# Wider matmuls and another order of steps in the recurrence of a two-layer decoder trunk

## The chip, the cores and the metric

The kernel runs on one core of one Trainium2 chip. The metric is the device time of one execution in microseconds (us). The kernel before takes 1372.79 us, the median of three runs (1372.4 to 1373.98).

## The reference, cut to what matters

One inference step of two layers on 544 tokens of width 1024: 512 prompt tokens and 8 samples of 4 tokens. Layer 0 mixes with a short convolution and windowed attention, layer 1 with HGRN2, a gated linear recurrence over 8 heads; each layer ends in a convolutional feed-forward. The change lies in the recurrence:

```python
def mixer_c(xn, S0, w_in, lb, norm_g, w_out):
    q, f, i, g = jnp.split(xn @ w_in, ...)             # 8 heads of 128 each
    log_f = jnp.logaddexp(jnp.log(lb), jnp.log1p(-lb) + jax.nn.log_sigmoid(fl))
    k_in = (1.0 - lb) * jax.nn.sigmoid(-fl)
    o, S = gla_chunked(q, k_in, i, log_f, S0)
    o = rms_norm(o, norm_g) * jax.nn.silu(g)
    return o @ w_out, S

# one chunk of gla_chunked, G the running sum of log_f within it
A = jnp.einsum('bhtd,bhsd,bhtsd->bhts', qc, kc, exp(G_t - G_s) where s <= t)
o = jnp.einsum('bhts,bhse->bhte', A, vc) + jnp.einsum('bhtd,bhde->bhte', qc * jnp.exp(G), S)
S = jnp.exp(G_last)[..., None] * S + jnp.einsum('bhsd,bhse->bhde', kc * jnp.exp(G_last - G), vc)
```

## The kernel before, in words

Activations lie with features on the 128 partitions and tokens in the free dimension (`T` = 544). Each weight unit of 1024x128 is split into a high part (`w_hi`, a cast on ScalarE, L844) and a low part (`w_lo`, a subtraction on VectorE, L1299); a half unit is 4 blocks, each multiplied by TensorE in three passes over two halves of the tokens (24 matmuls of 128x272, L428).

In layer 1 the projection `in_c` runs head by head, four units a head (gate f, query, value, output gate), so eight half units t = 0 to 7. The order is written out by hand on each engine: `head(hd, prev, ...)` runs half t and then `hgrn_tick(t, prev, cur)`, in which the recurrence of the previous head (`prev`) is finished and that of the current one (`cur`) prepared. A loop runs heads 1 to 6, head 0 and head 7 are written out, and the last ticks of the last head lie among the first halves of the output projection. Engines meet by semaphores alone: a wait on one holds whatever stands behind it on that engine.

The attention-like matrix A of a chunk (`CH` = 128 tokens, 4 chunks) is built from five parts. The diagonal part covers blocks of 8 tokens, from `E1` (queries) and `E2` (keys); four levels with spans 64, 32, 16 and 8 cover pairs of neighbouring spans, from `lev[0]` to `lev[3]`, each of which holds scaled keys and scaled queries in turn. In each, VectorE subtracts a reference value of `G` (`kd_and_diag`, `level_ops`), ScalarE takes exponentials (L1236, L1242), VectorE and GpSimd multiply by queries and keys (`level_q`, `key_level`), TensorE multiplies (`levels`, which = 0 for the diagonal, 1 to 4 for the levels), and masked copies on VectorE (`take_level`) or plain copies on ScalarE (L1209, L1213) move the needed blocks into `AT`. The names in the views leave numbers out: `lev` is any of the four, `c_E` is E1 or E2.

TensorE's ticks for the previous head: tick 0 the diagonal part and the chunk states (L732); tick 1 levels 1 and 2; tick 2 levels 3 and 4; tick 3 the sample states' update from `vbd` (L748), the output from `AT` and `Sst`, and the samples' output from their start states S0 (L762); tick 4 the sums of squares (L769), which wait for the samples' new states `Snew` (L1773 on VectorE). Ticks 5 and 6 transpose keys and values of the current head. `vbd` (L1744) is the samples' values spread out for L748.

In `levels`, this kernel computes only blocks that are used. The array has 128 stationary columns; a matmul here takes 64 or 32 of them, at positions that differ from one matmul to the next.

Of the kernel before, what the change touches and what calls it, by code (L numbers as in the profile page):

```python
# [32 lines left out]
ALU = mybir.AluOpType  # L33
# [3 lines left out]
P = 128  # L37
# [125 lines left out]
def build(nc, dram):  # L163
# [11 lines left out]
    with ctx:  # L175
# [237 lines left out]
        def _(pe):  # L413
# [283 lines left out]
            def levels(hd, which):  # L697
# [3 lines left out]
                for c in range(NCH):  # L701
                    cs = slice(c * CH, (c + 1) * CH)
                    if which == 1:
                        mm = pe.matmul(A[b][64 * (c % 2):64 * (c % 2) + 64, 64 * (c // 2):64 * (c // 2) + 64],
                                       lhs[:, c * CH:c * CH + 64], lhs[:, c * CH + 64:(c + 1) * CH], start=True, stop=True)
                    elif which == 2:
                        for n in range(2):
                            at, col = 32 * (2 * n + c % 2), c * CH + 64 * n
                            mm = pe.matmul(A[b][at:at + 32, 32 * (c // 2):32 * (c // 2) + 32], lhs[:, col:col + 32],
                                           lhs[:, col + 32:col + 64], start=True, stop=True)  # L710
                    else:
                        for n in range(4):
                            rows, block = slice(32 * n, 32 * n + 32), slice(c * CH + 32 * n, c * CH + 32 * n + 32)
                            out, moving = A[b][rows, block], rhs[:, block]
                            if which:
                                out = A[b][rows, c * 64 + 16 * n:c * 64 + 16 * n + 16]
                                moving = later(moving, SPANS[which - 1])
                            mm = pe.matmul(out, lhs[:, block], moving, start=True, stop=True)
                mm.then_inc(C["al_done"], 1)

            def hgrn_tick(t, prev, cur):

                if prev is not None:
# [19 lines left out]
                    if t == 3:  # L743
# [81 lines left out]
        def _(act):  # L825
# [341 lines left out]
            def hgrn_tick(t, prev, cur):  # L1167
# [35 lines left out]
                if prev is not None and t == 1:  # L1203
                    wide_, narrow = [z[:, 0:s].rearrange("p (c s) -> p c s", c=2) for z, s in ((A[2], 128), (A[3], 64))]
                    pairs = AT[:].rearrange("p (c r t) -> p r c t", c=2, r=2)
# [27 lines left out]
                if cur is not None:  # L1233
                    if t == 4:
                        act.wait_ge(C["diag_diff"], cur + 1)
                        act.activation(E1[:], E2[:], ACT.Exp)  # L1236
                        act.activation(E2[:], E2[:], ACT.Exp, scale=-1.0).then_inc(C["diag_exp"], 1)
# [15 lines left out]
                    if t == 6:  # L1253
# [33 lines left out]
        def _(dve):  # L1287
# [445 lines left out]
            def hgrn_tick(t, prev, cur):  # L1733
                if prev is not None:
# [333 lines left out]
```

## Time and profile before

| | |
|---|---|
| median of three runs | 1372.79 us |
| the profiled execution's own time | 1372.79 us |
| its span, first to last instruction | 1371.0 us, mean granted clock 0.992 |
| TensorE matmuls busy | 1331.7 us (97%), 11724 records |
| VectorE busy | 820.6 us (60%) |
| ScalarE busy | 590.2 us (43%) |
| GpSimd busy | 249.5 us (18%) |
| DMA | 123.37 MB, mean 90 GB/s |

PE in a row is TensorE's matmuls, PEld its weight loads, DVE VectorE, ACT ScalarE, POOL GpSimd. A float32 matmul of the recurrence shows as two records, each with a weight load; those of the projections are single. `128*32 128x16` is 128 rows by 32 stationary columns and 16 moving columns. A record's length includes its way through the array, so the distance from one start to the next tells what it costs. A timeline merges neighbours of one kind into one row with their count.

### The profile page before, as it was taken

Reading aid. Unit: us, or ns where it says so; the run is one execution under the profiler, and the core shown is the slowest. Engines: PE = TensorE matmul, PEld = TensorE weight load, DVE = VectorE, ACT = ScalarE, POOL = GpSimd, SP = SyncE. Lnnn points to the kernel's source line nnn. Section 1 sums busy time; section 2 is a strip of 40 time slices with the busy share of each in tenths; the row PEclk is TensorE's granted clock in tenths of the full one; section 3 lists DMA queues with packets and bytes.
Section 4 is the critical chain, followed back from the end, with each engine's and each line's share of the span. In section 5 each row is a group of like instructions: output and inputs, shape, how many; then the busy total and the mean of one; then the engine's idle time right before and its main releaser. Section 6 shows DMA issues by size and latency. Waiting matters only on the chain.

```text
span 1371.0 us, 30087 instructions
## 1 busy us (share of the span) xinstructions
PE 1331.7 (97%) x11724; PEld 1297.3 (95%) x11724; DVE 820.6 (60%) x1401; ACT 590.2 (43%) x1198; POOL 249.5 (18%) x373
## 2 busy tenths in 40 slices
PE   8999999999999999997999999989999999999997
PEld 8988999999999999996999999989999999999996
DVE  6467486656555632248788888867665555562224
ACT  5344354433333322236666666655533333332221
POOL 2123121111111101001222222212111111120000
PEclk9999999999999999999999999999999999999999
DMA  7411231222222322212222222323122232232211
GB/s 272 122 49 47 78 109 47 93 81 87 91 78 91 120 86 86 89 51 91 96 94 94 94 94 94 95 79 96 57 94 78 91 92 92 82 125 95 85 43 66
DMA packets 39682, 123.37 MB, mean 90 GB/s; under 512 B 4232, under 2 KB 12040, under 8 KB 39496
## 3 DMA queue, kind: packets, MB, share of 16 engines
q1 hardware_dynamic: 35400, 111.92, 25.1%
q10 hardware_dynamic: 4048, 10.20, 2.2%
q8 instruction: 41, 0.67, 0.2%
q0 software_dynamic: 176, 0.44, 0.1%
q14 instruction: 17, 0.14, 0.0%
HBM read 113.98 MB, written 8.57 MB: 89 GB/s over the span
## 4 chain that ended last, share of the span: by engine, by line
PE 77%; DVE 11%; ACT 6%; issue 5%; POOL 1%; DMA 0%; ACTq 0%; DVEq 0%; SPq 0%; POOLq 0%
PE acc L428 73%; DVE w_lo L1299 1%; ACT w_hi L844 1%; DVE lev L1646 1%; DVE x L1501 1%; ACT Snew L1251 1%; DVE Snew L1773 1%; DVE mix L1496 1%; DVE AT L1709 1%; PE aux L585 1%; DVE scratch L1759 1%; ACT AT L1213 0%; DVE h_lo L1308 0%; PE aux L597 0%; DVE lev L1652 0%
## 5 line engine op out<-in xcount | busy, mean ns | idle before, releaser
L1299 DVE TENSOR_TENSOR w_lo<-raw,w_hi 128x512 fp32r<-128x512 f32 (+1 forms) x372 | 316.3, 854 | 342.5 <-ACT w_hi L844 342.0
L428 PE MATMUL acc<-h_hi,w_hi 128*128 128x272 f32 x2208 | 478.7, 295 | 7.0 <-DVE h_lo L1308 2.4
L428 PE MATMUL acc<-h_hi,w_lo 128*128 128x272 f32 x2208 | 466.0, 289 | 0.0
L428 PE MATMUL acc<-h_lo,w_hi 128*128 128x272 f32 x2208 | 465.1, 289 | 0.0
L428 PEld LDWEIGHTS acc<-h_hi,w_hi 128*128 128x128 f32 x2208 | 351.6, 189 | 19.3 <-issue 8.0
L844 ACT CAST w_hi<-raw 128x512 fp32r<-128x512 f32 (+1 forms) x372 | 236.5, 642 | 288.2 <-PE acc L428 283.2
L428 PEld LDWEIGHTS acc<-h_lo,w_hi 128*128 128x128 f32 x2208 | 352.0, 190 | 0.2
L428 PEld LDWEIGHTS acc<-h_hi,w_lo 128*128 128x128 f32 x2208 | 349.6, 190 | 0.0
L428 PE MATMUL acc<-g_hi,w_hi 128*128 128x272 f32 x704 | 153.1, 288 | 0.0
L428 PE MATMUL acc<-g_hi,w_lo 128*128 128x272 f32 x704 | 153.0, 289 | 0.0
L428 PE MATMUL acc<-g_lo,w_hi 128*128 128x272 f32 x704 | 152.3, 288 | 0.0
L428 PEld LDWEIGHTS acc<-g_hi,w_hi 128*128 128x128 f32 x704 | 113.4, 188 | 0.1
L428 PEld LDWEIGHTS acc<-g_lo,w_hi 128*128 128x128 f32 x704 | 113.4, 189 | 0.1
L428 PEld LDWEIGHTS acc<-g_hi,w_lo 128*128 128x128 f32 x704 | 112.7, 189 | 0.0
L1924 POOL TENSOR_TENSOR scratch<-scratch,rstd 128x544 f32<-128x544 f32 x44 | 59.9, 1361 | 169.3 <-ACT scratch L1127 169.3
L1127 ACT ACTIVATE scratch<-scratch 128x544 f32<-128x544 f32 x44 | 29.0, 659 | 112.2 <-DVE scratch L1321 112.2
L1859 POOL TENSOR_TENSOR scratch<-scratch 128x272 f32<-128x272 f32 (+1 forms) x35 | 39.1, 1116 | 199.1 <-ACT scratch L994 151.3
L428 PE MATMUL acc<-y_hi,w_hi 128*128 128x272 f32 x256 | 69.6, 292 | 1.7 <-DVE y_lo L1764 1.6
L1133 ACT CAST g_hi<-scratch 128x544 f32 (+1 forms) x44 | 28.5, 647 | 98.1 <-DVE scratch L1605 93.6
L428 PE MATMUL acc<-y_hi,w_lo 128*128 128x272 f32 x256 | 68.8, 289 | 0.0
L428 PE MATMUL acc<-y_lo,w_hi 128*128 128x272 f32 x256 | 68.3, 287 | 0.0
L1123 ACT ACTIVATE scratch<-scratch,vec 128x544 f32<-128x544 f32 x44 | 33.0, 751 | 65.7 <-DVE scratch L1599 64.0
(247 smaller groups left out, 1424.4 us busy)
## 6 DMA issues: line engine op xcount, KB each, us to landing
raw<-in_w_up SPq DMA_DIRECT2D x88, 512.0 KB, 3.5
raw<-in_w_down SPq DMA_DIRECT2D x32, 704.0 KB, 4.1
raw<-in_w_in_c SPq DMA_DIRECT2D x32, 512.0 KB, 3.5
raw<-in_w_in_ab SPq DMA_DIRECT2D x18, 512.0 KB, 3.7
raw<-in_w_out_ab SPq DMA_DIRECT2D x8, 512.0 KB, 3.6
S<-in_state ACTq DMA_DIRECT2D x8, 512.0 KB, 3.6
o_ss<-Snew ACTq DMA_DIRECT2D x8, 512.0 KB, 2.7
raw<-in_w_out_c SPq DMA_DIRECT2D x8, 512.0 KB, 3.6
```

The costliest lines, as they stand in the source:

```text
L428: mm = pe.matmul(acc[out][:, t, 0:H], w[slot][:, wc], mv[:, kk_, t * H:(t + 1) * H], start=start and k == 0 and q == 0, stop=stop and k == ...
L585: mm = pe.matmul(A[g][:, j * 256 + lo_k:j * 256 + 256], q_sb[rows, 2 * pair + j, n * WIN:(n + 1) * WIN], k_sb[rows, (n - 1) * WIN + lo_k:( ...
L844: act.copy(w_hi[slot][:, to:to + kts * P], raw[n % 4][:, cols]).then_inc(hi_ready, 1)
L1123: act.activation(S[1][:], S[0][:], ACT.Copy, scale=vec[:, bass.ds(w + u + 2 * i, 1)]).then_inc(tap_ready, 1)
L1127: act.activation(S[2][:], S[1][:], ACT.Gelu_apprx_tanh).then_inc(act_done, 1)
L1133: act.copy(g_hi[:, u + 2 * i, :], S[3][:]).then_inc(g_hi_ready, 1)
L1251: i_ = act.activation(Snew[:, b, :], S0[:, b, :], ACT.Copy, scale=eG[:, last:last + 1])
L1299: dve.tensor_tensor(w_lo[slot][:, to], raw[n % 4][:, cols], w_hi[slot][:, to], ALU.subtract).then_inc(lo_ready, 1)
L1496: step.mark(dve.tensor_tensor(mix[:, k, cols(t)], mix[:, k, cols(t)], S[3][:, cols(t)], ALU.mult))
L1501: dve.scalar_tensor_tensor(x[:, k, cols(t)], mix[:, k, cols(t)], col(gain, k), x[:, k, cols(t)], ALU.mult, ALU.add).then_inc(x_new, 1)
L1859: pool.tensor_tensor(S[2][:, q], S[2][:, q], S[k % 2][:, q], ALU.add).then_inc(sq_added, 1)
L1924: pool.tensor_tensor(S[2][:], S[2][:], rstd[:], ALU.mult).then_inc(gate_ready, 1)
```

## The change: what it does

On TensorE, `levels` issues one matmul for each of the four chunks, over whole chunks: the diagonal as 128x128, level 1 as 64x64 (all at the same 64 output partitions), levels 2 to 4 as 128x64. The samples' output takes one matmul of 128 columns for a sample instead of four of 32. ScalarE copies levels 1 and 2 into `AT` with three copies in place of six.

The order of steps changes as well. VectorE makes `vbd` in tick 2 behind the masked copies instead of in tick 1. The first level's difference takes the place of the diagonal's in tick 3 (`kd_and_level0`); the diagonal's difference goes to tick 5 and the multiply with keys to tick 6; the products with queries each go one tick earlier, but for the last. ScalarE's exponentials of the diagonal go from t = 4 to t = 6, and GpSimd's product of E1 with the queries from the front of its list to before the last level.

```diff
@@ levels
-                    if which == 1:
-                        mm = pe.matmul(A[b][64 * (c % 2):64 * (c % 2) + 64, 64 * (c // 2):64 * (c // 2) + 64],
-                                       lhs[:, c * CH:c * CH + 64], lhs[:, c * CH + 64:(c + 1) * CH], start=True, stop=True)
-                    elif which == 2:
-                        for n in range(2):
-                            at, col = 32 * (2 * n + c % 2), c * CH + 64 * n
-                            mm = pe.matmul(A[b][at:at + 32, 32 * (c // 2):32 * (c // 2) + 32], lhs[:, col:col + 32],
-                                           lhs[:, col + 32:col + 64], start=True, stop=True)
-                    else:
-                        for n in range(4):
-                            rows, block = slice(32 * n, 32 * n + 32), slice(c * CH + 32 * n, c * CH + 32 * n + 32)
-                            out, moving = A[b][rows, block], rhs[:, block]
-                            if which:
-                                out = A[b][rows, c * 64 + 16 * n:c * 64 + 16 * n + 16]
-                                moving = later(moving, SPANS[which - 1])
-                            mm = pe.matmul(out, lhs[:, block], moving, start=True, stop=True)
+                    out, moving = A[b][:, cs], rhs[:, cs]
+                    rows = CH // 2 if which == 1 else CH
+                    if which:
+                        out = A[b][0:rows, c * (CH // 2):(c + 1) * (CH // 2)]
+                        moving = later(moving, SPANS[which - 1])
+                    mm = pe.matmul(out, lhs[:, c * CH:c * CH + rows], moving, start=True, stop=True)
@@ TensorE, tick 3
-                            for i in range(4):
-                                rows = slice(32 * i, 32 * i + 32)
-                                mm = pe.matmul(A[2][rows, b * TS:(b + 1) * TS], S0[:, b, rows],
-                                               qG[:, TP + b * TS:TP + (b + 1) * TS],
-                                               start=False, stop=True, skip_group_check=True)
+                            mm = pe.matmul(A[2][:, b * TS:(b + 1) * TS], S0[:, b, :], qG[:, TP + b * TS:TP + (b + 1) * TS],
+                                           start=False, stop=True, skip_group_check=True)
@@ ScalarE, t = 1 (copies), t = 4 and t = 6 (exponentials of the diagonal)
-                    for z in range(2):
-                        act.copy(pairs[0:64, z, :, 64:128], wide_[64 * z:64 * z + 64])
+                    act.copy(at[0:64, :, 64:128], wide_.rearrange("p (c s) -> p c s", c=NCH))
...
-                    for n in range(2):
-                        for z in range(2):
-                            i_ = act.copy(pairs[64 * n:64 * n + 32, z, :, 64 * n + 32:64 * n + 64],
-                                          narrow[32 * (2 * n + z):32 * (2 * n + z) + 32])
-                    i_.then_inc(C["al_copied"], 1)
+                    act.copy(at[0:32, :, 32:64], narrow[0:32, :, 0, :])
+                    act.copy(at[64:96, :, 96:128], narrow[64:96, :, 1, :]).then_inc(C["al_copied"], 1)
...
-                    if t == 4:
-                        act.wait_ge(C["diag_diff"], cur + 1)
-                        act.activation(E1[:], E2[:], ACT.Exp)
-                        act.activation(E2[:], E2[:], ACT.Exp, scale=-1.0).then_inc(C["diag_exp"], 1)
...
                     if t == 6:
+                        act.wait_ge(C["diag_diff"], cur + 1)
+                        act.activation(E1[:], E2[:], ACT.Exp)
+                        act.activation(E2[:], E2[:], ACT.Exp, scale=-1.0).then_inc(C["diag_exp"], 1)
@@ VectorE, hgrn_tick
-                    if t == 1:
+                    if t == 2:
+                        take_level(prev, 3)
+                        take_level(prev, 4)
                         dve.wait_ge(C["v_lo"], prev + 1)
...
                         dve.tensor_tensor(vbd[:], v3, own[:], ALU.mult).then_inc(C["vbd_ready"], 1)
-                    if t == 2:
-                        take_level(prev, 3)
-                        take_level(prev, 4)
```

The order as each engine gets it. First TensorE, the loop's ticks 0 to 3 for the previous head, before (projection and register instructions left out):

```order
L718 MATMUL aux<-c_E 32x32 x16
L729 MATMUL aux<-c_E 32x32
L732 MATMUL aux<-vt,kt 128x128 x4
...
L704 MATMUL aux<-lev 64x64 x4
L709 MATMUL aux<-lev 32x32 x8
...
L718 MATMUL aux<-lev 32x16 x32
...
L757 MATMUL aux<-AT_s,vt_s 128x32
L762 MATMUL aux<-c_qG,S 32x4 x32
```

and after:

```order
L708 MATMUL aux<-c_E 128x128 x4
L719 MATMUL aux<-c_E 32x32
L722 MATMUL aux<-vt,kt 128x128 x4
...
L708 MATMUL aux<-lev 64x64 x4
L708 MATMUL aux<-lev 128x64 x4
...
L708 MATMUL aux<-lev 128x64 x8
...
L747 MATMUL aux<-AT_s,vt_s 128x32
L750 MATMUL aux<-c_qG,S 128x4 x8
```

Sixteen matmuls become four (`c_E`), eight become four (level 2), 32 become eight twice over (levels 3 and 4, and the samples' S0); the number for level 1 stays.

VectorE in ticks 1 and 2, before; `v_s` is the samples' values, `own` a mask of ones:

```order
L1299 TENSOR_TENSOR w_lo<-raw,w_hi 128x512
L1744 TENSOR_TENSOR vbd<-v_s,own 96x1024
...
L1299 TENSOR_TENSOR w_lo<-raw,w_hi 128x512
...
L1688 COPY arrival<-aux 32x1
L1709 COPY_PREDICATED AT<-masks,aux 128x16x16
...
L1688 COPY arrival<-aux 32x1
L1709 COPY_PREDICATED AT<-masks,aux 128x32x8
...
L1782 SCALAR_TENSOR_TENSOR c_kk<-scratch,lb 128x544
...
L1783 TENSOR_SCALAR scratch<-scratch,lb 128x544
```

and after:

```order
L1282 TENSOR_TENSOR w_lo<-raw,w_hi 128x512
...
L1282 TENSOR_TENSOR w_lo<-raw,w_hi 128x512
...
L1667 COPY arrival<-aux 32x1
L1688 COPY_PREDICATED AT<-masks,aux 128x16x16
...
L1667 COPY arrival<-aux 32x1
L1688 COPY_PREDICATED AT<-masks,aux 128x32x8
L1725 TENSOR_TENSOR vbd<-v_s,own 96x1024
...
L1760 SCALAR_TENSOR_TENSOR c_kk<-scratch,lb 128x544
...
L1761 TENSOR_SCALAR scratch<-scratch,lb 128x544
```

`vbd` stood between the two subtractions of weights and now stands between the second masked copy and the keys `c_kk`.

VectorE in ticks 5 to 7, from the subtraction for `y_lo`, before:

```order
L1764 TENSOR_TENSOR y_lo<-scratch,y_hi 128x544
...
L1652 TENSOR_TENSOR lev<-lev,c_qn 128x4x64
L1803 TENSOR_TENSOR c_E<-c_E,c_kk 128x544
...
L1299 TENSOR_TENSOR w_lo<-raw,w_hi 128x512
L1646 TENSOR_TENSOR lev<-c_G 128x512
...
L1652 TENSOR_TENSOR lev<-lev,c_qn 128x8x32
L1808 TENSOR_TENSOR v_s<-vt_s,v_hi_s 32x128
L1722 TENSOR_TENSOR c_gn<-acc,rstd 128x544
```

and after:

```order
L1742 TENSOR_TENSOR y_lo<-scratch,y_hi 128x544
L1780 TENSOR_TENSOR c_E<-c_G 128x512
L1782 TENSOR_TENSOR c_E<-c_G 128x32
...
L1635 TENSOR_TENSOR lev<-lev,c_qn 128x8x32
...
L1282 TENSOR_TENSOR w_lo<-raw,w_hi 128x512
L1629 TENSOR_TENSOR lev<-c_G 128x512
...
L1635 TENSOR_TENSOR lev<-lev,c_qn 128x16x16
L1789 TENSOR_TENSOR v_s<-vt_s,v_hi_s 32x128
L1791 TENSOR_TENSOR c_E<-c_E,c_kk 128x544
L1701 TENSOR_TENSOR c_gn<-acc,rstd 128x544
```

The difference of the diagonal (`c_E<-c_G`) now stands here, and the multiply `c_E<-c_E,c_kk` comes behind two of the query products, right ahead of the output gate `c_gn`.

## Rows read from the trace of the kernel before

**Rows 1.** The page, chain that ended last: shares of the span by engine.
```profile
PE 77%; DVE 11%; ACT 6%; issue 5%; POOL 1%; DMA 0%; ACTq 0%; DVEq 0%; SPq 0%; POOLq 0%
```

**Rows 2.** Stretches: length, busy us (instructions) by engine, clock, DMA share, GB/s.
```profile
694.30:728.40 34.10, 33.03 (x420) 31.47 (x419) 28.08 (x53) 22.64 (x56) 9.55 (x8) 1.00 0.29 94
```

**Rows 3.** Timeline of PE, ticks 1 and 2: start us, length us, instruction, count.
```profile
696.93 0.41 PE L428 MATMUL acc<-h_hi,w_lo 128*128 128x272 f32 x2
697.27 0.45 PE L704 MATMUL aux<-lev 128*64 128x64 f32 x8
697.65 0.33 PE L709 MATMUL aux<-lev 128*32 128x32 f32 x16
...
698.27 0.41 PE L428 MATMUL acc<-h_lo,w_hi 128*128 128x272 f32 x2
...
700.77 0.41 PE L428 MATMUL acc<-h_hi,w_lo 128*128 128x272 f32 x2
701.11 0.74 PE L718 MATMUL aux<-lev 128*32 128x16 f32 x64
701.78 0.52 PE L428 MATMUL acc<-h_hi,w_hi 128*128 128x272 f32 x2
702.13 0.42 PE L428 MATMUL acc<-h_lo,w_hi 128*128 128x272 f32 x2
```

**Rows 4.** Timeline of PE, tick 3.
```profile
705.20 0.73 PE L748 MATMUL aux<-vbd,kt_s 96*128 96x512 f32 x2
...
706.22 0.39 PE L756 MATMUL aux<-c_qG,Sst 128*128 128x128 f32 x2
...
707.12 0.39 PE L756 MATMUL aux<-c_qG,Sst 128*128 128x128 f32 x2
...
707.76 0.72 PE L762 MATMUL aux<-c_qG,S 128*32 128x4 f32 x64
...
708.82 0.42 PE L428 MATMUL acc<-h_lo,w_hi 128*128 128x272 f32 x2
```

**Rows 5.** Timeline of PE, tick 0 of the next head.
```profile
726.92 0.46 PE L718 MATMUL aux<-c_E 128*32 128x32 f32 x32
...
727.36 1.16 PE L732 MATMUL aux<-vt,kt 128*128 128x128 f32 x8
```

**Rows 6.** Grouped weight loads: count, busy us, mean ns, idle before them, releasers.
```profile
L754 PEld LDWEIGHTS aux<-AT,vt 128*128 128x128 f32 x64 | 9.7, 191 | 0.7
...
L718 PEld LDWEIGHTS aux<-lev 128*32 128x32 f32 x512 | 5.1, 110 | 1.7 <-DVE Sst L1660 0.7
...
L704 PEld LDWEIGHTS aux<-lev 128*64 128x64 f32 x64 | 2.5, 136 | 1.9 <-issue 0.9
...
L748 PEld LDWEIGHTS aux<-vbd,kt_s 96*128 96x128 f32 x16 | 2.4, 188 | 2.6 <-DVE AT L1709 2.1 <-issue 0.4
L769 PEld LDWEIGHTS aux<-scratch,ones 128*128 128x128 f32 x16 | 2.4, 188 | 7.7 <-DVE Snew L1773 7.7
```

**Rows 7.** Timeline of DVE in the same head, idle time before a row in brackets.
```profile
700.02 1.21 DVE L1744 TENSOR_TENSOR vbd<-v_s,own 96x1024 fp32r<-96x1024 f32 x1
703.53 0.69 DVE L1299 TENSOR_TENSOR w_lo<-raw,w_hi 128x512 fp32r<-128x512 f32 x1 [2.30 <-ACT w_hi L844]
...
705.07 0.77 DVE L1782 SCALAR_TENSOR_TENSOR c_kk<-scratch,lb 128x544 f32<-128x544 f32 x1
...
710.64 0.69 DVE L1676 TENSOR_TENSOR c_E<-c_G 128x512 f32<-128x512 f32 x1
...
711.34 1.28 DVE L1773 TENSOR_TENSOR Snew<-Snew,aux 128x512 f32<-128x512 f32 x2
...
723.21 0.96 DVE L1652 TENSOR_TENSOR lev<-lev,c_qn 128x256 f32<-128x256 f32 x1
724.09 0.71 DVE L1803 TENSOR_TENSOR c_E<-c_E,c_kk 128x544 f32<-128x544 f32 x1
```

**Rows 8.** Timeline of ACT, tick 1.
```profile
702.01 0.85 ACT L1213 COPY AT<-aux 32x64 f32<-32x64 f32 x4
```

More of the change, by code:

```diff
@@ L1203, in hgrn_tick @@
                 if prev is not None and t == 1:
-                    wide_, narrow = [z[:, 0:s].rearrange("p (c s) -> p c s", c=2) for z, s in ((A[2], 128), (A[3], 64))]
-                    pairs = AT[:].rearrange("p (c r t) -> p r c t", c=2, r=2)
+                    at = AT[:].rearrange("p (c t) -> p c t", c=NCH)
+                    wide_, narrow = A[2][0:64, 0:TP // 2], A[3][:, 0:TP // 2]
+                    narrow = narrow.rearrange("p (c n s) -> p c n s", c=NCH, n=2)
                     act.wait_ge(C["al_taken"], 4 * prev + 2)
                     act.wait_ge(C["al_done"], 6 * prev + 3)
-                    for z in range(2):
-                        act.copy(pairs[0:64, z, :, 64:128], wide_[64 * z:64 * z + 64])
+                    act.copy(at[0:64, :, 64:128], wide_.rearrange("p (c s) -> p c s", c=NCH))
                     act.wait_ge(C["al_done"], 6 * prev + 4)
-                    for n in range(2):
-                        for z in range(2):
-                            i_ = act.copy(pairs[64 * n:64 * n + 32, z, :, 64 * n + 32:64 * n + 64],
-                                          narrow[32 * (2 * n + z):32 * (2 * n + z) + 32])
-                    i_.then_inc(C["al_copied"], 1)
+                    act.copy(at[0:32, :, 32:64], narrow[0:32, :, 0, :])
+                    act.copy(at[64:96, :, 96:128], narrow[64:96, :, 1, :]).then_inc(C["al_copied"], 1)
                 if cur is not None:
@@ L1674, in kd_and_diag @@
                                   ALU.subtract).then_inc(C["kd_diff"], 1)
[L1675 to L1679 removed]
+                level_ops(0, cur)
             def kdT_lo(cur):
@@ L1800, in hgrn_tick @@
                         kdT_lo(cur)
-                    level_q(0, cur)
+                    gp, gs_ = G[:, 0:TP].rearrange("p (c s) -> p c s", s=8), sample(G[:, TP:T])
+                    dve.tensor_tensor(E2[:, 0:TP].rearrange("p (c s) -> p c s", s=8), gp,
+                                      gp[:, :, 3:4].broadcast_to([P, TP // 8, 8]), ALU.subtract)
+                    dve.tensor_tensor(sample(E2[:, TP:T]), gs_, gs_[:, :, 1:2].broadcast_to([P, NB, TS]),
+                                      ALU.subtract).then_inc(C["diag_diff"], 1)
+                    level_q(1, cur)
+                if t == 6:
+                    level_ops(3, cur)
+                    level_q(2, cur)
+                    dve.wait_ge(C["v_hi"], cur + 1)
+                    dve.tensor_tensor(v3_s[R1, :], vt_s[:], v_hi_s[:], ALU.subtract).then_inc(C["v_lo"], 1)
                     dve.wait_ge(C["diag_exp"], cur + 1)
                     dve.tensor_tensor(E2[:], E2[:], kk[:], ALU.mult).then_inc(C["diag_ready"], 1)
-                if t == 6:
-                    level_ops(3, cur)
-                    level_q(1, cur)
-                    dve.wait_ge(C["v_hi"], cur + 1)
-                    dve.tensor_tensor(v3_s[R1, :], vt_s[:], v_hi_s[:], ALU.subtract).then_inc(C["v_lo"], 1)
                 if t == 7:
-                    level_q(2, cur)
                     level_q(3, cur)
@@ L1951, in hgrn @@
                 if cur is not None:
-                    if prev is None:
-                        pool.wait_ge(rescaled, RESCALED["in_c"] + 2)
-                    pool.wait_ge(evac, tile("in_c", 1) + 4 * cur)
-                    pool.wait_ge(C["diag_exp"], cur + 1)
-                    pool.tensor_tensor(E1[:], E1[:], qn[:], ALU.mult).then_inc(C["diag_ready"], 1)
-                    for l in range(4):
+                    for l in range(3):
                         key_level(l, cur)
```

19 lines of the change are left out of this document (10 added, 9 removed).

## The prediction

> **What bounds the kernel now.** I read the chain of waits first: TensorE (PE) holds 77% of it, VectorE (DVE) 11%, ScalarE (ACT) 6% [rows 1]. So time is to be won or lost in PE's own stream, and in the few places where PE stands still. The change touches only the recurrence of layer 1, so the table of stretches comes next, over one head: in 34.1 us PE is busy 33.0, DVE 28.1, ACT 22.6, GpSimd (POOL) 9.6, at the full granted clock [rows 2]. PE is the bound, and DVE is only 6 us behind it. Then PE's timeline in that head shows what the changed lines cost between two projection pairs (L428, one pair every 0.25 us), the grouped list of weight loads shows what a load costs by its width and who kept PE waiting, and DVE's and ACT's timelines show what the waits hang on.
>
> A head is eight half units of projection, 3.0 us each; behind half t PE runs "tick t" of the recurrence. Ticks 0 to 4 work on the previous head. One float32 matmul is two records, each with its own weight load.
>
> **The price of a record.** A record with 128 stationary columns: from 706.22 to 707.12 run eight of them (only the first and last row stand there), 0.90 us, so 0.112 each [rows 4]. Records with 32 stationary columns run four at a time in four column groups: 64 of them take 0.67 us with 16 moving columns (701.11 to 701.78) [rows 3], and the 64 with 4 moving columns at 707.76 finish in a like time, with a next pair at 708.82 [rows 4]; 32 with 32 moving columns take under 0.44 [rows 5]. Sixteen moving columns or four make no difference, so the moving side doesn't set the price: the weight load does. The grouped loads agree: mean 191 ns at 128 columns, 136 at 64, 110 at 32 [rows 6], about 0.8 ns for each further column, hence some 0.1 us for 128 and a quarter of it for 32. Four narrow loads in four column groups overlap; one wide load replaces four overlapped narrow ones at four times the length. The question of the change is whether fewer, wider matmuls cost less. By this they cost more.
>
> The Trainium skill, "TensorE: Matmul & The Clock Gate", section "LDWEIGHTS", says that a load costs its columns at 1.2 per ns and not its rows: 107 ns for 128. The slope in rows 6 agrees.
>
> **The change, tick by tick (per head, eight heads).**
> - Tick 2, levels 3 and 4: 32 matmuls of 32x16 become 8 of 128x64. Now: pairs at 700.77 and, after the one in between, 702.13, so 1.36 less two pairs of 0.25 = 0.86 [rows 3]. Then: 16 records x 0.112 = 1.79. **+0.93.**
> - Tick 1, levels 1 and 2. Now: 698.27 - 696.93 - 0.50 = 0.84 [rows 3]. Then: level 1 keeps 4 matmuls of 64x64, but all in the same 64 columns instead of two alternating groups. Eight records at half the wide price, 0.056, are 0.45 where four rounds were 0.22; the 0.38 from 697.27 to 697.65 leaves 0.16 for the change of array shape. Level 2 is 8 records x 0.112 = 0.90 instead of 16 narrow ones. With 0.09 for entering (697.27 instead of 697.18) it is 0.09 + 0.45 + 0.16 + 0.90 = 1.60. **+0.76.**
> - Tick 0, the diagonal: 16 matmuls of 32x32 become 4 of 128x128. Now 34 narrow records stand in 0.44 (726.92 to 727.36) [rows 5], about 0.17 of it entering and leaving the narrow shape, which the one sample matmul left there still pays; 0.27 for the 32. Then 8 x 0.112 = 0.90. **+0.63.**
> - Tick 3, the sample states: 32 matmuls of 32x4 become 8 of 128x4. Now 708.82 - 707.76 - 0.25 = 0.81 [rows 4]; then 16 x 0.112 = 1.79. **+0.98.**
>
> Sum 3.30 per head, 26.4 us over eight. These wide records with few moving columns stand nowhere in the trace in a row. Bound above: a second record 0.13 behind the first, the price if a little is lost per load (+0.02 x 40 records x 8 = 6 us). Bound below: loads wholly hidden and the moving side alone, half the price at 64 columns. I take 0.112, since narrow records already showed the load to decide.
>
> **Waits that this pushes aside.** PE's loads wait 7.7 us in all for the new state at the head's tick 4 (seven times), 2.5 before tick 3 for the masked copies into AT, 0.9 more at level 1 and 0.7 at levels 3 and 4 [rows 6]. About 11.8 in all. They are waits for DVE and ACT chains that start when half t=1 ends. PE reaches these points later now, so I look at whether the chains do too.
>
> `vbd` (1.21 us) is moved from tick 1, where DVE then stood idle 2.30 us until ACT had cast the weights, to behind the two masked copies in tick 2, ahead of `c_kk`, which starts at 705.07 [rows 7]. Queued behind it are `c_kk`, the gates, the scan, and the new state that PE waits for. Against it, ACT's AT copies go from six to three (the last four took 0.85) [rows 8], which lets the cast and so DVE start some 0.5 earlier. The chain is 0.65 later, less 0.1 because one level difference replaces two diagonal ones: the new state ends at 711.34 + 1.28 + 0.55 = 713.2 instead of 712.6 [rows 7]. PE stood ready at about 711.6, 7.7 / 7 = 1.1 before it was released; it now comes 0.76 + 0.93 + 0.98 later, less the 0.4 it loses before tick 3: 713.9. So 0.7 of cover, and the wait goes. `vbd` itself ends near 705.7, and PE, which reached its matmul at 705.20 [rows 4] after a wait of 0.3, wants it at 704.9 + 0.76 + 0.93 = 706.6: cover 0.9. **-11.8.**
>
> **The diagonal's late operands.** The exponentials of the diagonal go from ACT's t=4 to t=6, DVE's difference from t=3 to t=5, and DVE's multiply E2 behind `lev3`, the second and third query products and `v3_s`. Today the multiply ends at 724.09 + 0.71 = 724.8 [rows 7], PE wants it at 726.92 [rows 5]: 2.1 spare. New ahead of it: the differences, 0.69 as at 710.64 and a small one, 0.8; the weights' subtraction and `lev3`, of the same size, 0.68 each; two products of about 0.45, `v3_s` 0.28; and gone is the first product, 0.96 at 723.21, stretched beside POOL [rows 7]. That is 2.4 in all. ACT casts a little sooner in exchange, since the two exponentials no longer stand before the first level. It is a draw; I put 0.2 us per head here, **+1.5**, between 0 and 1.0 per head.
>
> POOL's E1 product moves behind three level products, with slack of 3 us before the last one; nothing waits for it longer than for E2. Freed DVE time elsewhere is no gain, as PE is the bound. The first head runs none of the changed matmuls; I put it at nothing.
>
> **Sum.** 26.4 - 11.8 + 1.5 = +16.1 on the profiled execution, 1372.79 us (span 1371.0), which is also the median of the runs shown. **Forecast 1389.**
>
> **Rivals.**
> - Loads hide behind each other when there are no column groups (wide records at the moving side's price: 0.056 for 64 moving columns, hardly more than a narrow one for 4). Growth is then 0.63 + 0.31 + 0.04 - 0.5. For it: the array may load ahead. Against: narrow records are load-bound, rows 3 to 5. But PE would then stand again before the new state, which is 0.55 later than now, so a head grows by 0.55 + 0.63 = 1.2: 1382.
> - Loads overlap in part: half way between, 0.084. Forty records x 0.028 = 1.1 less, growth 2.2 per head, 17.4 in all. PE arrives 1.1 sooner, near 712.8, so 0.4 of the wait for the new state stays, 3 us: 17.4 - 11.8 + 3 = +8.6, 1381. Rows 4 speak against it, where the load can't be told from 128 moving columns, though, so it is not out. The Trainium skill's 81 ns ("TensorE: Matmul & The Clock Gate", "Back-to-back issue gap") would be this case; rows 4 disagree with it for float32 at the very width it names.
> - New waits. DVE's multiply for the diagonal, or the new state behind `vbd`, comes later than counted, because DVE's operations stretch where POOL works beside them (the first product's 0.96 is such a one). Then the 11.8 is not won or 1 us per head is lost at tick 0: 1395 to 1399.
> - The other side: not slower. It needs one mechanism, the waits all gone and wide records cheap. Growth equals 11.8 at 1.48 per head; with 40 records whose price can fall that is 0.112 - 1.82 / 40 = 0.066 us. From there down the kernel is faster, by 8 at the hidden price (3.8 - 11.8): 1365. For it: 11.8 us of waits is real and stands on DVE and ACT, not PE. Against: as in the first rival, cheap records let PE come early and wait.
> - The change may not do what it says if a wide matmul still were split; the order of instructions shows 4, 4, 4, 8 and 8 of them, so no.
>
> **Numbers.** Forecast as worked 0.66, loads hidden 0.10, half hidden 0.06, new waits 0.14, the other side 0.04. My own case spans 1384 to 1394; the range takes in most of hidden loads and new waits: 1380 to 1398. Faster by over 0.2% (2.7 us, about what a measurement tells from no change) 0.03, within 0.02, slower 0.95.
>
> **What would show it.** In the profile after: records L750 and L708 with `lev` spaced 0.112; ticks of 2.1 (0), 1.6, 1.8 and 4.2 us; no wait of PE for Snew and none before the matmul with `vbd`; a head of 36 to 37 us. If the spacing is near 0.06, or PE waits over 0.5 us per head for Snew or for the diagonal's operands, that step was wrong.

## The result and the profile after

The changed kernel takes 1404.28 us (median of four runs, 1403.52 to 1406.04), the kernel before 1372.6 (1371.47 to 1373.98). The ratio is 1.023, with a 95% interval of 1.0217 to 1.0245. Two executions far outside all others of their kernels, 6408.75 us of order_only and 1625.83 of s0_one_group, are left out of the times and ratios below. The forecast was 1389 with a range of 1380 to 1398: the sign was right, and the time lies 15 us above the forecast and outside the range. The profiled execution took 1404.15 us, with a span of 1402.4 against 1371.0: +31.4 us, where +16.1 was forecast.

The chain of waits after, shares of the span by engine:

```profile
PE 85%; DVE 9%; issue 3%; ACT 2%; POOL 1%; DMA 0%; ACTq 0%; SPq 0%; DVEq 0%; POOLq 0%
```

TensorE (PE) has grown from 77% to 85% [rows 1]: the path now runs more through PE itself.

PE's timeline after, in one head: levels 3 and 4 between two projection pairs, then the samples' states in tick 3, then the diagonal in tick 0 of the next head:

```profile
705.74 0.41 PE L428 MATMUL acc<-h_hi,w_lo 128*128 128x272 f32 x2
705.99 1.89 PE L708 MATMUL aux<-lev 128*128 128x64 f32 x16
...
708.03 0.41 PE L428 MATMUL acc<-h_lo,w_hi 128*128 128x272 f32 x2
...
713.25 1.95 PE L750 MATMUL aux<-c_qG,S 128*128 128x4 f32 x16
715.06 0.49 PE L428 MATMUL acc<-h_hi,w_hi 128*128 128x272 f32 x2
...
733.19 1.16 PE L708 MATMUL aux<-c_E 128*128 128x128 f32 x8 [0.82 <-DVE c_E L1791]
```

Levels 3 and 4 cost 708.03 - 705.74 - 0.50 = 1.79 us, where they cost 0.86 [rows 3]: 16 records in 1.71 (705.99 to 707.70), and 0.08 more until the next pair, which starts 0.33 later instead of 0.25. The samples' states take 1.81 (713.25 to 715.06), 0.113 a record. Measured in this way at every tick, with waits left out, the inserted work of a head grows by:

| tick | before | after | growth | forecast |
|---|---|---|---|---|
| 0, diagonal | 1.52 | 2.16 | +0.64 | +0.63 |
| 1, levels 1 and 2 | 0.84 | 1.70 | +0.86 | +0.76 |
| 2, levels 3 and 4 | 0.86 | 1.79 | +0.93 | +0.93 |
| 3, vbd, outputs, S0 | 3.23 | 4.35 | +1.12 | +0.98 |

That is 3.55 a head and 28.4 us over eight. The weight loads, grouped as in [rows 6], say why (count, busy us, mean ns of one, idle before them):

```profile
L750 PEld LDWEIGHTS aux<-c_qG,S 128*128 128x128 f32 x128 | 14.9, 191 | 0.3
L708 PEld LDWEIGHTS aux<-c_E 128*128 128x128 f32 x64 | 7.8, 191 | 10.1 <-DVE c_E L1791 6.2 <-issue 3.8
L738 PEld LDWEIGHTS aux<-vbd,kt_s 96*128 96x128 f32 x16 | 2.5, 190 | 0.0
L756 PEld LDWEIGHTS aux<-scratch,ones 128*128 128x128 f32 x16 | 2.8, 207 | 0.0
```

A wide load has a mean of 191 ns with 4 moving columns as with 128, and nothing idles any longer before `vbd` (2.6 before) or before the new state (7.7 before). In their place 10.1 us of idle time stand before the diagonal. The waits of PE in the recurrence (engine, line, waited for, us, times, longest):

```profile
PE aux L708 <- DVE c_E L1791: 4.9, 6, 0.9
PE aux L708 <- issue: 3.6, 1, 3.6
```

The last part is in the table of stretches: two heads, then two pieces of the second of them (length, busy of PE, PEld, DVE, ACT, POOL, then clock, DMA share, GB/s):

```profile
699.00:736.10 37.10, 36.28 (x292) 35.25 (x291) 28.88 (x53) 22.13 (x53) 9.43 (x8) 1.00 0.24 87
773.30:811.90 38.60, 37.76 (x292) 36.73 (x291) 28.85 (x53) 22.12 (x53) 9.38 (x8) 0.96 0.25 83
785.00:789.40 4.40, 4.40 (x38) 4.15 (x36) 3.64 (x7) 1.17 (x2) 0.00 (x0) 1.00 0.00 0
789.70:793.00 3.30, 3.30 (x17) 3.30 (x16) 1.60 (x3) 1.61 (x4) 1.34 (x1) 0.50 0.79 307
```

Both heads hold the same 292 records, but the second is 1.5 us longer, at a mean clock of 0.96. Behind its tick 3, in which PE was busy throughout, the granted clock is 0.50, the lower of its two levels (1.2 GHz instead of 2.4). PE's own rows show where:

```profile
787.55 1.95 PE L750 MATMUL aux<-c_qG,S 128*128 128x4 f32 x16
...
789.70 0.66 PE L428 MATMUL acc<-h_lo,w_hi 128*128 128x272 f32 x2
790.15 0.66 PE L428 MATMUL acc<-h_hi,w_lo 128*128 128x272 f32 x2
...
921.75 1.13 PE L708 MATMUL aux<-c_E 128*128 128x128 f32 x8 [3.65 <-issue]
```

From 789.70 a pair takes 0.45 us instead of 0.25. The recurrence of this execution has four such stretches behind a tick 3 (from 677.0, 789.7, 902.3 and 939.9), and a fifth from 922.8 right behind the 3.65 us wait of the last head. In the kernel before, the recurrence has none from 656.0 on.

**The books.** Work of PE +28.4. Waits gone -12.1 (the new state 8.0, before `vbd` 2.9, the samples' mask and state 1.2, from the starts in PE's timeline). Waits new +8.8: six at the diagonal of 0.97 to 1.0 make 5.9, and that of the last head is 3.8 instead of 0.9. Five stretches at half clock, 1.5 to 1.6 each, taken as +8.0. The 10 us at half clock around 650 stand in both kernels; the one near 75 us, in code that is the same, was shorter in this execution:

```profile
72.00:81.00 9.00, 9.00 (x63) 8.69 (x63) 3.76 (x10) 3.42 (x12) 0.80 (x1) 0.81 0.09 7
```

and in the execution of the kernel before:

```profile
72.00:81.00 9.00, 9.00 (x51) 8.67 (x51) 3.75 (x10) 1.88 (x5) 0.81 (x1) 0.62 0.00 0
```

Twelve records more in the same time, some 1.5 us. The sum is 28.4 - 12.1 + 8.8 + 8.0 - 1.5 = 31.6, against 31.4 measured; the single terms are good to some tenths.

### The profile page after: what moved, and what is told of

The parts are those of the page before. It is cut to its first block, busy times and chain, and to the rows that moved or that the text cites. A ratio compares the mean times of both kernels' runs of the same rounds, so it can differ in the third digit from the quotient of the medians.

```text
span 1402.4 us, 28008 instructions
## 1 busy us (share of the span) xinstructions
PE 1362.2 (97%) x10700; PEld 1331.6 (95%) x10700; DVE 825.1 (59%) x1401; ACT 586.2 (42%) x1174; POOL 247.0 (18%) x373
## 4 chain that ended last, share of the span: by engine, by line
PE 85%; DVE 9%; issue 3%; ACT 2%; POOL 1%; DMA 0%; ACTq 0%; SPq 0%; DVEq 0%; POOLq 0%
PE acc L428 75%; PE aux L708 3%; DVE w_lo L1282 1%; PE aux L750 1%; DVE lev L1635 1%; DVE scratch L1737 1%; DVE h_lo L1291 1%; PE aux L722 1%; DVE x L1484 1%; DVE mix L1479 1%; DVE lev L1629 1%; PE aux L744 1%; PE aux L585 0%; PE aux L597 0%; PE aux L746 0%
```

## The experiments

The edits are named by what they take of the change: W the wide matmuls of `levels` with ScalarE's three copies, S the wide matmuls for S0, V the later `vbd`, D the later diagonal with the new order of the level operations. The change is W, S, V and D. Ratios are to the kernel before, of runs on the same chip.

### Which part costs what

**wide_only** is W and S in the order of the kernel before:

```diff
@@ against the changed kernel: VectorE; ScalarE's exponentials and POOL's product go back likewise
-                    if t == 2:
-                        take_level(prev, 3)
-                        take_level(prev, 4)
+                    if t == 1:
                         dve.wait_ge(C["v_lo"], prev + 1)
...
-                kd_and_level0(cur)
+                kd_and_diag(cur)
...
-                    level_q(1, cur)
+                    level_q(0, cur)
+                    dve.wait_ge(C["diag_exp"], cur + 1)
+                    dve.tensor_tensor(E2[:], E2[:], kk[:], ALU.mult).then_inc(C["diag_ready"], 1)
```

> The wide matmuls (levels, samples' output, the three copies into AT) in the order of before. Theory: the two traces add up as +28.4 us for the wide matmuls, -12.1 for waits that go, +8.8 for the diagonal's late operands and +6.4 for four stretches at half clock. Here the diagonal is early, so +16.3 and, if the low clock comes from the wide matmuls themselves, +6.4: 1395. Rival 1, the low clock comes from PE's wait for the late diagonal: 1389. Rival 2, the order costs nothing by itself and the wide matmuls all: 1404.

Measured: 1400.63, ratio 1.0203 [1.0181, 1.0225]. PE waits only once in the recurrence, 0.7 us. Even so the kernel is only 3.65 faster than with the whole change and 5.6 above what was expected: half clock now comes behind tick 3 in every head, eight times, where the changed kernel has it five times in all. One of the eight tick 3s and what follows it:

```profile
712.70:718.30 5.60, 5.60 (x46) 5.35 (x45) 5.11 (x9) 1.81 (x6) 0.00 (x0) 1.00 0.32 86
718.50:721.80 3.30, 3.30 (x15) 3.24 (x15) 0.00 (x0) 0.58 (x2) 1.35 (x1) 0.50 0.51 156
```

PE is busy in all 5.60 us before it, and the other heads have no wait before tick 3 either, so no wait of PE sets these off.

**wide_vbd** adds V to it:

```diff
@@ against the changed kernel: D alone is undone (as in wide_only, shown in part), V stays
-                    level_q(1, cur)
+                    level_q(0, cur)
+                    dve.wait_ge(C["diag_exp"], cur + 1)
+                    dve.tensor_tensor(E2[:], E2[:], kk[:], ALU.mult).then_inc(C["diag_ready"], 1)
```

> As wide_only, and vbd behind the masked copies as in after. Theory: covered by 0.9 us at tick 3 and 0.7 at tick 4, so within 1 us of wide_only, and no wait of PE before the matmul with vbd or for Snew. Rival: vbd pushes the new state past PE's arrival, +4 to +8 us against wide_only.

Measured: 1399.81, 1.0194 [1.0169, 1.022], the same as wide_only within the intervals, with as many stretches at half clock. Under the wide matmuls the later `vbd` costs nothing.

**wide_diag** is W, S and D, with `vbd` where it was:

```diff
@@ against the changed kernel
-                    if t == 2:
-                        take_level(prev, 3)
-                        take_level(prev, 4)
+                    if t == 1:
                         dve.wait_ge(C["v_lo"], prev + 1)
...
+                    if t == 2:
+                        take_level(prev, 3)
+                        take_level(prev, 4)
```

> As wide_only, and the late diagonal as in after; vbd stays early. Theory: PE waits 1.0 us per head for E2's multiply and 3.8 at the last head, +8.8 against wide_only, 1404. Rival: the late diagonal costs only with vbd also late (both on VectorE): 1396 to 1399.

Measured: 1405.14, 1.0235 [1.0213, 1.0258], as the whole change. The waits at the diagonal are back (5.0 us in six, and 3.6). Behind a tick 3 there are three stretches at half clock (from 681.5, 719.0 and 869.2), and a fourth follows the long wait of the last head (from 927.2). So D adds 7.9 us of waits (8.6 for 0.7) and has half clock four times instead of eight; the net, 4.5, hides both.

**narrow_vbd** and **narrow_diag** are V alone and D alone, with all matmuls narrow:

```diff
@@ narrow_vbd, against the kernel before
-                    if t == 1:
-                        dve.wait_ge(C["v_lo"], prev + 1)
-                        v3 = v3_s[:].rearrange("p (a b) -> p a b", a=1).broadcast_to([3 * NB * TS, NB, P])
-                        dve.tensor_tensor(vbd[:], v3, own[:], ALU.mult).then_inc(C["vbd_ready"], 1)
                     if t == 2:
...
+                        dve.wait_ge(C["v_lo"], prev + 1)
+                        v3 = v3_s[:].rearrange("p (a b) -> p a b", a=1).broadcast_to([3 * NB * TS, NB, P])
+                        dve.tensor_tensor(vbd[:], v3, own[:], ALU.mult).then_inc(C["vbd_ready"], 1)
@@ narrow_diag, against the kernel before; ScalarE's exponentials, POOL's product and the rest of VectorE's order go with it
-                    kd_and_diag(cur)
+                    kd_and_level0(cur)
...
+                    dve.wait_ge(C["diag_exp"], cur + 1)
+                    dve.tensor_tensor(E2[:], E2[:], kk[:], ALU.mult).then_inc(C["diag_ready"], 1)
                 if t == 7:
-                    level_q(2, cur)
                     level_q(3, cur)
```

> Before, with the late vbd of after alone. Theory from the run with the whole order of after: the wait before the matmul with vbd grows from 0.3 to 1.25 us in seven heads, the one for the new state shrinks by 0.1: +6, 1379. It costs only where no wide matmuls cover it. Rival: the two waits share one chain and the second shrinks by as much as the first grows: 1373 to 1375.

> Before, with the late diagonal of after alone. Theory: PE waits 1.0 us at tick 0 in six heads and 3.8 at the last (0.9 before), +8.8: 1381.5, and 1.7 to 3.4 more if the clock falls after the 3.8. Rival: without wide matmuls or late vbd the wait at tick 0 is longer, since PE comes 0.6 earlier per head: 1386.

Measured: narrow_vbd 1379.05, 1.0061 [1.0042, 1.0079]; narrow_diag 1379.19, 1.0055 [1.0038, 1.0072]. Waits in the first:

```profile
PE aux L748 <- DVE vbd L1746: 8.7, 8, 1.4
PE aux L769 <- DVE Snew L1772: 6.5, 7, 0.9
```

and in the second:

```profile
PE aux L769 <- DVE Snew L1768: 5.5, 7, 0.9
PE aux L718 <- DVE c_E L1808: 5.1, 6, 0.9
PE aux L718 <- issue: 3.6, 1, 3.6
```

`vbd` is the very same move that cost nothing in wide_vbd; here it makes PE stand 1.1 us a head. The diagonal's wait, 5.1 and 3.6, is that of the changed kernel: it belongs to the order of steps, and the wide matmuls neither make nor cover it.

**order_only** is both of these edits together, V and D, with all matmuls as before:

```diff
@@ against the kernel before
-                    if t == 1:
-                        dve.wait_ge(C["v_lo"], prev + 1)
...
-                    kd_and_diag(cur)
+                    kd_and_level0(cur)
```

> Before's narrow matmuls with the order of after (late diagonal, late vbd). Theory: the late diagonal keeps PE waiting 1 us at tick 0 in six heads and about 4 in the last, and the new state comes 0.3 later: +11, 1384; no low clock in the recurrence. Rival: the waits come only because the wide matmuls move the engines against each other, 1373 to 1376.

Measured: 1387.97, 1.0104 [1.0079, 1.0128]. PE's waits in the recurrence:

```profile
PE aux L748 <- DVE vbd L1741: 7.8, 8, 1.2
PE aux L769 <- DVE Snew L1767: 5.8, 7, 0.8
PE aux L718 <- DVE c_E L1807: 5.1, 6, 0.9
PE aux L718 <- issue: 3.7, 1, 3.7
```

The order alone costs 15.2 us of span (1386.2 for 1371.0); 1384 was expected, without the wait for `vbd`. By the ratios the two parts add up to the whole within the intervals (0.61% and 0.55% for 1.04%). Their spans, 1376.8 both, make it look like more than the sum, 15.2 for 5.8 and 5.8, but both executions have a stretch near 75 us of 3.4 us, where those of order_only and of the kernel before have 6.8.

### The cost of S0, and the half clock

**s0_wide** puts S alone into the kernel before, **after_s0_narrow** takes S alone out of the changed one:

```diff
@@ s0_wide, against the kernel before (after_s0_narrow: the reverse, against the changed kernel)
-                            for i in range(4):
-                                rows = slice(32 * i, 32 * i + 32)
-                                mm = pe.matmul(A[2][rows, b * TS:(b + 1) * TS], S0[:, b, rows],
-                                               qG[:, TP + b * TS:TP + (b + 1) * TS],
-                                               start=False, stop=True, skip_group_check=True)
+                            mm = pe.matmul(A[2][:, b * TS:(b + 1) * TS], S0[:, b, :], qG[:, TP + b * TS:TP + (b + 1) * TS],
+                                           start=False, stop=True, skip_group_check=True)
```

> Before, with only the samples' output as eight 128x4 matmuls instead of 32 of 32x4. Theory: +1.12 us a head at tick 3, of which the wait for Snew (1.2 a head, seven heads) takes back nearly all: +1 us; and if the half clock comes after these slow 1.8 us of almost no moving columns, stretches at half clock appear right behind tick 3, +1.6 each, four of them: 1380. Rival on the clock: it needs the levels' wide matmuls or the late diagonal too, then no low clock here: 1374. Rival on the price: cheaper here than 0.112 a record, then 1372 or less.

> After, with the samples' output back to 32 matmuls of 32x4. Theory: tick 3 is 1.12 us shorter in eight heads, -9; PE then comes to tick 4 just as the new state is ready (it has 1.1 to spare in after), so no wait returns; and the stretches at half clock, which all begin at the end of tick 3, go: -6. 1389. Rival: the low clock belongs to the levels' wide matmuls: it stays, 1395.

Measured: s0_wide 1376.61, 1.0036 [1.0025, 1.0048]; after_s0_narrow 1392.79, 1.0141 [1.0122, 1.0159]. In s0_wide tick 3, its wait included, goes from 3.66 to 4.75 (+1.09, 8.7 in all). The wait for the new state behind it, 8.0 in the books above, falls to 0.8 and gives most of that back. Its trace, of the fastest of ten executions, has half clock behind one tick 3 (from 910.3), where four were expected. Taken out of the changed kernel the same matmuls give 11.5 us, or 9.3 between the two executions with a trace. There it is 9.0 of work (1.12 x 8) and 6.4 for four stretches at half clock, less 1.6 for a longer stretch behind the last head, 3.1 for one near 75 us (10.2 us long instead of 3.4) and 0.9 for the wait for the new state, of which 0.1 a head comes back: 9.8. Behind its tick 3:

```profile
787.40:790.40 3.00, 3.00 (x24) 3.00 (x24) 3.00 (x6) 1.87 (x4) 0.99 (x1) 1.00 0.57 153
...
913.00:919.80 6.80, 5.79 (x26) 5.53 (x27) 5.14 (x14) 4.82 (x13) 2.13 (x2) 0.52 0.27 80
```

Full clock. In the recurrence only the stretch behind the 3.8 us wait of the last head stays (second row), 6.8 us long.

**s0_wide_64** tells the width of the weights from the number of moving columns:

```diff
@@ against the changed kernel
-                            mm = pe.matmul(A[2][:, b * TS:(b + 1) * TS], S0[:, b, :], qG[:, TP + b * TS:TP + (b + 1) * TS],
+                            mm = pe.matmul(A[2][:, 64 * (b % 4) + 128:64 * (b % 4) + 192], S0[:, b, :], qG[:, 64 * b:64 * b + 64],
```

> After, with 64 moving columns instead of 4 in each of the eight wide matmuls of the samples' output, so the output is not the reference's there; weights, count and order are the same. Theory on the price: a record costs its weight load, so tick 3 stays at 4.35 us. Theory on the clock: it falls because the array had almost nothing to move in these 1.8 us; now it doesn't, four stretches of 1.6 us go, 1398. Rival on the price: moving columns count too, tick 3 grows by 0.5 or more. Rival on the clock: it stays as in after, 1404.

Measured: 1401.26, 1.0203 [1.0182, 1.0224]. PE in tick 3, and the stretch behind it:

```profile
787.86 2.00 PE L750 MATMUL aux<-c_qG,S 128*128 128x64 f32 x16
789.67 0.50 PE L428 MATMUL acc<-h_hi,w_hi 128*128 128x272 f32 x2
790.00 0.41 PE L428 MATMUL acc<-h_lo,w_hi 128*128 128x272 f32 x2
...
789.30:793.30 4.00, 4.00 (x32) 3.92 (x32) 2.31 (x5) 2.13 (x5) 1.35 (x1) 1.00 0.77 252
```

Sixteen times the moving columns cost nothing (1.81 from 787.86 to 789.67, as with four): the load sets the price. And the granted clock stays at 1.00, though PE does the same for the same time and the DMA engines are as busy behind it (0.77 here, 0.79 in the changed kernel). Of the suspects, the wait, the DMA burst and the matmuls with few moving columns, only the last is different here. Each kernel has one trace, but the mean granted clocks of all executions agree with it: 0.985 to 0.987 in the changed kernel, 0.988 to 0.990 here, 0.988 to 0.989 in after_s0_narrow. The gain, 3.0 us, is less than four stretches of 1.6, since in this execution the one behind the last head's wait was 6.8 us long instead of 3.4, and the one near 75 us was as long as in the kernel before.

**s0_one_group** leaves S0's matmuls narrow and sends all of them to the same 32 partitions:

```diff
@@ against the kernel before
-                                mm = pe.matmul(A[2][rows, b * TS:(b + 1) * TS], S0[:, b, rows],
+                                mm = pe.matmul(A[2][0:32, b * TS:(b + 1) * TS], S0[:, b, rows],
```

> Before, with all 32 matmuls of 32x4 of the samples' output sent to the same 32 output partitions, so that part of the output is not the reference's; same count, width and moving columns. Theory: narrow loads are cheap only because four column groups load at once; in one group each of the 64 records costs a load of 32 columns, 0.03 us, 2.0 instead of 0.67: tick 3 is +1.4, of which the wait for the new state takes 1.2 in seven heads: 1375. Rival: a narrow record costs its issue whatever its place: tick 3 and the time as before, 1372.6.

Measured: 1376.38, 1.0039 [1.0023, 1.0055], in two groups, five executions of 1375.4 to 1376.4 and four of 1380.7 to 1382.1. The slower four have the lower granted clock, 0.986 to 0.988 for 0.990 to 0.991; the trace is of the faster group, so where they lost it is not shown. PE in tick 3:

```profile
776.34 2.19 PE L762 MATMUL aux<-c_qG,S 128*32 128x4 f32 x64
778.46 0.53 PE L428 MATMUL acc<-h_hi,w_hi 128*128 128x272 f32 x2
```

The 64 narrow records take 2.12 us in one column group, 0.033 each, where they took some 0.7 in four [rows 4]. So it is the overlap of four column groups that the wide matmuls give up, as the prediction had it: 16 wide records (1.81) lie near 64 narrow ones that don't overlap (2.12), not near 64 that do. The Trainium skill, "TensorE: Matmul & The Clock Gate", section "LDWEIGHTS (loading the stationary operand)", gives a load its columns over 1.2 in ns, 27 for 32 and 107 for 128; 33 and 113 a record are these, with some 6 ns more.

### What the waits were worth

The wide matmuls took away 12.1 us of waits by coming late. **snew_first** asks what it is worth to bring the new state early instead, **snew_take_first** does the same for the masked copies as well:

```diff
@@ both, against the kernel before
                 if prev is not None and t == 3:
-                    if cur is not None:
-                        kd_and_diag(cur)
                     dve.wait_ge(C["s0_scaled"], prev + 1)
...
                                           A[z][:].rearrange("p (a b) -> p a b", a=4), ALU.add).then_inc(C["snew_ready"], 1)
+                    if cur is not None:
+                        kd_and_diag(cur)
@@ snew_take_first as well: the copies ahead of the weights' subtraction
-                    if t == 2:
+                    if t == 2 and cur is None:
...
+                    if t == 2 and prev is not None:
+                        take_level(prev, 3)
+                        take_level(prev, 4)
                     for q in halves_at(t, prev is None):
```

> Before, with VectorE adding the samples' new state ahead of the differences for kd and the diagonal in tick 3, not behind them. Theory: PE's wait of 1.1 us at tick 4 (seven heads) goes and nothing else comes late, since kd and the diagonal have over 2 us to spare: -7.5, 1365. Rival: kd or the first level then comes late and the wait moves to tick 5: 1370 to 1373.

> As snew_first, and VectorE takes levels 3 and 4 ahead of the weights' subtraction in tick 2. Theory: the wait of 0.3 to 0.4 before the matmul with vbd goes too, -2.5 more, 1362. Rival: the subtraction or the keys behind it come late instead: as snew_first.

Measured: snew_first 1367.39, 0.9961 [0.995, 0.9973]; snew_take_first 1365.06, 0.9955 [0.9938, 0.9971]. What is left of waits in the second:

```profile
PE aux L704 <- DVE AT_s L1739: 1.8, 5, 0.7
PE acc L428 <- DVE y_lo L1764: 1.6, 1, 1.6
...
PE aux L748 <- DVE AT L1709: 0.2, 1, 0.2
```

The wait for the new state (6.2 in this view before) is gone, without any matmul made longer. Some of it comes back elsewhere: the first row was 0.7 before. In snew_first PE also waits 2.0 before the matmul with `vbd`, which the earlier copies bring to 0.2. Both kernels beat the kernel before, the second by 0.45%, and it is the fastest of all that ran. The intervals of the two overlap, so the times do not tell the one from the other.

## Why the prediction was wrong

Two steps failed: the diagonal's late operands, a term put far too small, and the clock, which had no term. The price of a record, the ticks and the waits pushed aside came out nearly as worked.

- **The price of a record** was right: 0.112 was taken, and 0.113 measured in tick 3 at 4 and at 64 moving columns, 0.107 in tick 2. The rivals of hidden and half hidden loads fall, and the other side with them. The reason given is borne out by s0_one_group.
- **The ticks** came out at +3.55 a head for +3.30, 2.0 us over eight. Ticks 1 and 3 miss 0.10 and 0.14. Most of that is the 0.08 that a group of wide matmuls costs on leaving, too (0.33 to the next pair instead of 0.25), which the working took as gone with the narrow shape. Tick 2 came out exactly by luck: the same 0.08 is missing there, and 16 records took 1.71 where 1.79 was put.
- **The waits pushed aside** were right: -12.1 for -11.8. So was the cover of `vbd`: no wait in wide_vbd, and 1.1 us a head without the wide matmuls (narrow_vbd). The new state ended at 717.0, with PE at 718.15 for it.
- **"It is a draw"** is the first step that failed. The diagonal's late operands were put at +1.5 and cost +8.8. The list of what VectorE does ahead of the multiply was complete; its durations were those of operations that stand alone, but for the one that went. VectorE's timeline after:

```profile
727.13 1.23 DVE L1780 TENSOR_TENSOR c_E<-c_G 128x512 f32<-128x512 f32 x1
728.29 0.72 DVE L1782 TENSOR_TENSOR c_E<-c_G 128x32 f32<-128x32 f32 x1
...
730.48 1.58 DVE L1635 TENSOR_TENSOR lev<-lev,c_qn 128x256 f32<-128x256 f32 x1
...
732.41 0.73 DVE L1791 TENSOR_TENSOR c_E<-c_E,c_kk 128x544 f32<-128x544 f32 x1
```

and POOL's beside it:

```profile
727.02 0.80 POOL L1952 TENSOR_TENSOR lev<-lev,c_kk 128x256 f32<-128x256 f32 x1 [2.06 <-ACT lev L1223]
728.15 0.81 POOL L1952 TENSOR_TENSOR lev<-lev,c_kk 128x256 f32<-128x256 f32 x1 [0.34 <-ACT lev L1223]
...
730.33 1.45 POOL L1945 TENSOR_TENSOR c_E<-c_E,c_qn 128x544 f32<-128x544 f32 x1 [1.37 <-ACT c_E L1236]
```

Before, the small difference and the product had stood clear of POOL:

```profile
711.24 0.18 DVE L1678 TENSOR_TENSOR c_E<-c_G 128x32 f32<-128x32 f32 x1
...
725.93 0.41 DVE L1652 TENSOR_TENSOR lev<-lev,c_qn 128x256 f32<-128x256 f32 x1
```

The large difference takes 1.23 for 0.69 [rows 7], the small one 0.72 for 0.18, the product 1.58 for 0.41: 2.25 us more. Each of the three ends only after POOL's operation beside it has (the product at 732.06, POOL's at 730.33 + 1.45 = 731.78). That is the rule of the Trainium skill, "SBUF — State Buffer", section "Who interferes with whom": the two engines share a pair of ports under an exclusive lock. This trace agrees. It also holds a case for comparison. In the first head the same large difference starts ahead of POOL's operation, not behind it, and keeps its 0.69, while the small one, which starts behind it, takes 0.73:

```profile
650.46 0.69 DVE L1780 TENSOR_TENSOR c_E<-c_G 128x512 f32<-128x512 f32 x1
```

and POOL:

```profile
650.95 0.80 POOL L1952 TENSOR_TENSOR lev<-lev,c_kk 128x256 f32<-128x256 f32 x1 [1.99 <-ACT lev L1223]
```

No run kept POOL away from the three, so what the kernel would gain without it is an estimate. PE's turn was at 732.2 and the multiply ended at 733.1. Without the 2.25 VectorE alone would have been through 1.3 early. ScalarE would then have been the later one: its exponentials wait for the differences, and behind them come its copies of the values, which `v_s` and so the multiply wait for:

```profile
729.05 0.66 ACT L1235 ACTIVATE c_E<-c_E 128x544 f32<-128x544 f32 x1 [0.97 <-DVE c_E L1782]
...
731.37 0.30 ACT L1244 COPY v_s<-v_hi_s 32x128 f32<-32x128 f32 x1
```

Moved up by their 0.97 us of waiting, the copies end at 730.7 and the multiply at about 731.7, still 0.5 early. So the stretching is enough to make the wait, though ScalarE's chain stood in no term. Another error hid part of the miss: from the end of `y_lo` to the end of the multiply went 6.0 us, 4.4 more than before where 2.4 was put, but `y_lo` ended 5.1 before PE's turn instead of 3.7 (727.13 to 732.2, 723.21 to 726.92). The rival of new waits named this mechanism and this price, 1 us a head; its 1395 to 1399 still lies below the measured time.
- **The last head** is part of the same step. The prediction counted eight equal heads. Behind the last one no half of projection stands between VectorE's chain and PE's tick, so the later multiply is seen whole: 3.8 us for 0.9. The profile puts this wait down to "issue", but the multiply runs right up to it:

```profile
920.92 0.73 DVE L1791 TENSOR_TENSOR c_E<-c_E,c_kk 128x544 f32<-128x544 f32 x1
```

It ends at 921.65 and PE's matmul starts at 921.75.
- **The clock** is the second step that failed. It had no term at all, and the prediction read the full granted clock of [rows 2] as holding for the changed kernel too: about +8.0, or 6.5 net of the shorter stretch near 75 us. s0_wide_64 and after_s0_narrow show that S0's wide matmuls with four moving columns bring four of the five stretches. They do not show why such a tick sets one off in all eight heads of wide_only, in four of the changed kernel, in three of wide_diag and in one of s0_wide; that stays open. The fifth, behind the long wait of the last head, stands in all six kernels with D and in none without it. In the changed kernel and wide_diag it is 3.4 us long, in after_s0_narrow, narrow_diag, order_only and s0_wide_64 6.8.

In the sum: 26.4 - 11.8 + 1.5 = 16.1 was forecast, and 2.0 (ticks), -0.3 (waits), 7.3 (diagonal and last head) and 6.5 (clock) were missing.

## What to carry to other kernels

Count small matmuls by their weight loads and by column groups, not by their number: four narrow records in four groups cost less than half of one wide record (0.044 against 0.113 us), however few columns move. Before work is moved behind a chain on VectorE, see where GpSimd will run beside it and take the operations' lengths from such a place, and follow the first and last pass of the loop by themselves. A wait that other work covers is worth only what the covering costs less: here 12.1 us of waits were bought with 28.4 of matmuls, while moving one addition on VectorE ahead of the differences beside it removed the wait for the new state, 8.0 of the 12.1, and made the kernel 5.2 us faster with no longer matmul.

## What was not expected of the hardware

- PE fell to the lower level of its clock while it was busy without a gap: 5.60 of 5.60 us busy, then 0.50 for 3.3 us, in wide_only, and with no wait before it in each of its eight heads, behind 16 records with 128 stationary and 4 moving columns. In the changed kernel it fell so in four heads of eight, with 64 moving columns in the same time in none. A stretch cost 1.5 us there (38.6 against 37.1 for a head of the same records).
- Loads of 32 columns overlap across four column groups and not within one: 64 records in some 0.7 us over four groups, 2.12 in one.
- A VectorE operation of 0.18 us took 0.72 beside one of GpSimd of 0.81, and one of 0.41 took 1.58 beside one of 1.45, each begun just behind GpSimd's. One of 0.69 begun 0.5 us ahead of GpSimd's kept its 0.69.
